# Shared keys and values projected from unnormalised rows with 1/rms as a column, and a new order of the side-bank work in the attention

### Which function is being tuned?

```python
def rmsnorm(x, g):
    xf = x.astype(jnp.float32)
    y = xf * lax.rsqrt(jnp.mean(xf * xf, axis=-1, keepdims=True) + EPS)
    return (y * g.astype(jnp.float32)).astype(x.dtype)

def shared_kv(h, g_kv, w_kv, g_fox_k, w_fg, b_fg):
    B, S, _ = h.shape
    hn = rmsnorm(h, g_kv)
    k, v = jnp.split(hn @ w_kv, 2, axis=-1)
    k = rmsnorm(k.reshape(B, S, FOX_HEADS, FOX_HEAD_DIM), g_fox_k)
    v = v.reshape(B, S, FOX_HEADS, FOX_HEAD_DIM)
    logf = jax.nn.log_sigmoid((hn @ w_fg + b_fg).astype(jnp.float32))
    return k, v, logf

# layer B (l = 1), q from its own rmsnorm(h, g_mix[1]) @ w_in[1]
#   logit[t,s] = q.k / 8 + f_q[t] - f_k[s], causal softmax, times v   (f: cumulative logf)
h = h + jnp.concatenate([tok, mo], axis=-1) @ w_out[l]
h = h + swiglu(rmsnorm(h, g_ffn[l]), w_gu[l], w_down[l])
```

### What was edited?

It has two parts.

In the shared-key stage the rows go to TensorE times the gain alone. The sum of squares of each token is made as a column (`column_sums`: tokens on the partitions, 32 matmuls with one column), turned into 1/rms (`rcol`), and ScalarE applies it as the per-partition scale of the copies out of PSUM; a third ScalarE pass makes the squares of the keys, which VectorE did. The product with the key gain goes from VectorE to GpSimd (`gained`), the cast of the keys from ScalarE to VectorE. Layer B's norms take the same 1/rms: four f32 matmuls spread the column over the partitions (`spread_rstd`), in place of eight squares on ScalarE and eight matmuls. The projection of a chunk stands ahead of the keys of the chunk two before, keys, values and small sums have PSUM banks of their own, the running sum of the gates is taken from the chunk before instead of by `lfsum`, and half of `w_kv` is loaded some stages earlier.

In the attention the transposes of the decode step leave `narrow_slot` and stand at the start of the next group of four blocks, and both halves of most output projections stand in one block or in two that follow each other at other places of the group.

```diff
...
+TINY = (2, 6)
...
-NSQ = {0: (0, 1, 4, 5), 1: (12, 13, 16, 17), 2: (20, 21, 24, 25)}
 NSUM = {0: 9, 1: 22, 2: 30}
 OPG = {(1, o): o for o in range(8)}
-OPG.update({(2, o): o * 3 // 2 for o in range(8)})
-OPG.update({(3, o): 2 * o for o in range(8)})
-OPS = {(J, g): o for (J, o), g in OPG.items()}
+OPG.update({(2, o): g for o, g in enumerate((0, 1, 2, 4, 5, 8, 10, 11))})
+OPG.update({(3, o): g for o, g in enumerate((0, 1, 3, 5, 7, 9, 11, 13))})
+WHOLE = {(J, n_ * (J + 1)) for J in (1, 2, 3) for n_ in (1, 2, 3)} | {(J, NSUM[J] // 4) for J in (1, 2)}
+OPS = {}
+for (J_, o_), g_ in OPG.items():
+    OPS[(J_, 4 * g_ + 1, 0)] = o_
+    OPS[(J_, 4 * g_ + (1 if (J_, g_) in WHOLE else 2), 1)] = o_
...
+        def column_sums(i, pool):
+            key = ("nc", i)
+            bk = B.take(pool, key)
+            w.wait_ge(*B.empty(key))
+            for kk in range(8):
+                w.wait_ge(*T.at("sq", (("kv", i), kk)))
+            for t in range(4):
+                for kk in range(8):
+                    mm = e.matmul(bk[:, t:t + 1], lhsT=XK[i][:, kk, t * 128:(t + 1) * 128], rhs=ones_b[:, 0:1],
+                                  start=kk == 0, stop=kk == 7)
+            mm.then_inc(*B.full(key))
...
+        def spread_rstd(J, pool):
+            key = ("nb", "mix", 1, J)
+            bk = B.take(pool, key)
+            w.wait_ge(*B.empty(key))
+            w.wait_ge(*T.at("rcol", J))
+            for t in range(4):
+                mm = e.matmul(bk[:, t * 128:(t + 1) * 128], lhsT=rcol[:, J * 4 + t:J * 4 + t + 1].to_broadcast([128, 128]),
+                              rhs=ident, start=True, stop=True)
+            mm.then_inc(*B.full(key))
...
-            for key, wt in ((("kk", i, t), wk), (("kv", i, t), wv), (("kf", i, t), wfg)):
-                bk = B.take(ALL, key)
+            for key, wt, pool in ((("kk", i, t), wk, (0,)), (("kv", i, t), wv, (1,)), (("kf", i, t), wfg, TINY)):
+                bk = B.take(ALL if i == 4 else pool, key)
...
-                    w.wait_ge(*T.at("lfsum", gc - 1))
-                    mm = e.matmul(bk[:, 0:8], lhsT=ones_f, rhs=lfsum[:, :], start=False, stop=True)
+                    w.wait_ge(*B.drained(("kc",) + KVCH[gc]))
+                    mm = e.matmul(bk[:, 0:8], lhsT=cst[:, C_E127:C_E127 + 128], rhs=fcum[:, gc - 1, :], start=False, stop=True)
...
+        def side_slot():
+            s = count["slot"]
+            count["slot"] += 1
+            step_bias(s, TINY)
+            step_values(s - 2)
+            step_transposes(s, (7,))
+            step_scores(s - 1, SIDE)
+
         for q in range(1, 19):
+            if q <= 16:
+                i, t = KVCH[q]
+                project(i, t)
+                if i < 3 and t == 2:
+                    column_sums(i + 1, TINY)
+                elif i == 3 and t == 0:
+                    spread_rstd(0, SIDE)
             if q >= 3:
                 keys(*KVCH[q - 2])
+                if KVCH[q - 2][1] == 3:
+                    tile_end(KVCH[q - 2][0])
             if q <= 16:
-                i, t = KVCH[q]
-                if t == 2:
-                    norm(NEXT[i])
-                project(i, t)
-            if q >= 3 and KVCH[q - 2][1] == 3:
-                tile_end(KVCH[q - 2][0])
-            if q <= 16:
-                slot()
+                side_slot()
...
+                if k % 4 == 0:
+                    step_transposes(count["slot"], SIDE)
+                for half in range(2):
+                    if (J, k, half) in OPS:
+                        out_part(J - 1, OPS[(J, k, half)], half, SIDE)
                 if turned(J, k) is not None:
                     turn(J, turned(J, k))
-                if k % 4 < 2 and (J, k // 4) in OPS:
-                    out_part(J - 1, OPS[(J, k // 4)], k % 4, SIDE)
                 if J < 3 and k == NSUM[J]:
-                    norm(("mix", 1, J + 1))
+                    spread_rstd(J + 1, SIDE)
...
+        def column_rstd(i):
+            key = ("nc", i)
+            w.wait_ge(*B.filled(key))
+            e.activation(out=rcol[:, i * 4:i * 4 + 4], in_=B.t(key)[:, 0:4], func=AF.Ln, scale=1.0 / D, bias=EPS).then_inc(*B.drain(key))
+            w.wait_ge(*B.drained(key))
+            e.activation(out=rcol[:, i * 4:i * 4 + 4], in_=rcol[:, i * 4:i * 4 + 4], func=AF.Exp, scale=-0.5).then_inc(*T.inc("rcol", i))
...
-            e.copy(out=(ktok_s if i == 4 else ktok2)[:, :], in_=B.t(kk_)[:, :]).then_inc(*B.drain(kk_))
+            if i == 4:
+                w.wait_ge(*B.filled(kv))
+                w.wait_ge(*stg_free(("sv", i, t)))
+                e.copy(out=stg_t(("sv", i, t))[:, 0:512], in_=B.t(kv)[:, :]).then_inc(*B.drain(kv))
+                w.wait_ge(*B.filled(kk_))
+                e.copy(out=ktok_s[:, :], in_=B.t(kk_)[:, :]).then_inc(*B.drain(kk_))
+            else:
+                r = rcol[:, i * 4 + t:i * 4 + t + 1]
+                w.wait_ge(*T.at("rcol", i))
+                w.wait_ge(*B.filled(kk_))
+                if q > 2:
+                    w.wait_ge(*T.at("kn", ("k",) + KVCH[q - 2]))
+                e.activation(out=ktoks[q % 2][:, :], in_=B.t(kk_)[:, :], func=AF.Identity, scale=r)
+                if q > 1:
+                    w.wait_ge(*T.at("kss", ("k",) + KVCH[q - 1]))
+                e.activation(out=ktmp2[:, :], in_=B.t(kk_)[:, :], func=AF.Square, scale=r).then_inc(*B.drain(kk_))
+                w.wait_ge(*B.filled(kv))
+                w.wait_ge(*stg_free(("sv", i, t)))
+                e.activation(out=stg_t(("sv", i, t))[:, 0:512], in_=B.t(kv)[:, :], func=AF.Identity, scale=r).then_inc(*B.drain(kv))
...
-                if J < 3 and k in NSQ[J]:
-                    q = NSQ[J].index(k)
-                    squares(("mix", 1, J + 1), B.filled(("ip", 1, J, CHUNKS[7])), range(2 * q, 2 * q + 2))
                 if J < 3 and k == NSUM[J]:
-                    norm_rstd(("mix", 1, J + 1))
+                    spread_slot(J + 1)
...
+        def scaled_rows(i, part=range(8)):
+            for kk in part:
+                w.wait_ge(*B.filled(("nc", i)))
+                e.tensor_scalar(out=XK[i][:, kk, :], in0=hT[i][:, kk, :], scalar1=vcol(V_GKV + kk), scalar2=None,
+                                op0=ALU.mult).then_inc(*T.inc("xn", (("kv", i), kk)))
...
+        def spread_rstd(J):
+            key = ("nb", "mix", 1, J)
+            s, before = SPREAD[J]
+            w.wait_ge(*B.filled(key))
+            if before is not None:
+                w.wait_ge(*before())
+            e.tensor_copy(out=rstds[s][:, :], in_=B.t(key)[:, :]).then_inc(*B.drain(key))
+
+        def spread_norm(J, part):
+            u = ("mix", 1, J)
+            src, dst, g, n = NORMS[u]
+            s = SPREAD[J][0]
+            w.wait_ge(*B.drained(("nb",) + u))
+            w.wait_ge(*(B.filled(("ip", 1, J - 1, CHUNKS[7])) if J else B.filled(("kf", 2, 3))))
             for kk in part:
                 e.scalar_tensor_tensor(out=dst[:, kk, 0:n], in0=src[:, kk, 0:n], scalar=vcol(g + kk), in1=rstds[s][:, 0:n],
                                        op0=ALU.mult, op1=ALU.mult).then_inc(*T.inc("xn", (u, kk)))
...
+                e.tensor_reduce(out=sm[:, 0:8], in_=h8(ktmp2), op=ALU.add, axis=AX.X).then_inc(*T.inc("kss", u))
+                w.wait_ge(*B.filled(("kf", i, t)))
+                w.wait_ge(*T.at("rcol", i))
+                e.scalar_tensor_tensor(out=sm[:, 24:32], in0=B.t(("kf", i, t))[:, 0:8], scalar=rcol[:, i * 4 + t:i * 4 + t + 1],
+                                       in1=vecs[:, V_BFG:V_BFG + 8], op0=ALU.mult, op1=ALU.add).then_inc(*B.drain(("kf", i, t)))
+                w.wait_ge(*B.drained(("kv", i, t)))
                 e.tensor_copy(out=Vp[i][:, t, :, 0:64], in_=h8(stg_t(("sv", i, t)))).then_inc(*T.inc("vp", (i, t)))
...
+                e.tensor_tensor(out=h8(ktoks[q % 2]), in0=h8(ktoks[q % 2]), in1=sm[:, 16:24].unsqueeze(2).to_broadcast([128, 8, 64]),
+                                op=ALU.mult).then_inc(*T.inc("kn1", u))
...
+        def cast_keys(q):
+            i, t = KVCH[q]
+            u = ("k", i, t)
+            w.wait_ge(*T.at("kn", u))
+            if q > 2:
+                w.wait_ge(*B.filled(("kt",) + KVCH[q - 2]))
+            e.tensor_copy(out=sq[q % 2][:, :], in_=stg_t(("sk", i, t))[:, 0:512]).then_inc(*T.inc("kb16", u))
...
+                if k % 4 == 0:
+                    step_keys(count["slot"])
+                if (J, k, 1) in OPS:
+                    out_proj(1, J - 1, [OPS[(J, k, 1)]])
                 if turned(J, k) is not None:
                     turn(J, turned(J, k))
-                if k % 4 == 1 and (J, k // 4) in OPS:
-                    out_proj(1, J - 1, [OPS[(J, k // 4)]])
-                if J < 3 and NSUM[J] < k <= NSUM[J] + 4:
-                    q = k - NSUM[J] - 1
-                    norm(("mix", 1, J + 1), range(2 * q, 2 * q + 2))
                 if k % 4 == 3:
                     narrow_slot()
                 if BLOCKS[J][k][1] == nk - 1:
                     normalised(J, BLOCKS[J][k][0])
```

(123 more changed lines are left out.)

29 lines of the change are left out of this document (2 added, 27 removed).

### Where does the old version spend its time?

One profiled execution on the slowest core, in us unless ns is written; L12 is line 12 of the kernel. 1 busy time (PEld: TensorE's weight loads), 2 busy tenths in 40 slices (PEclk: granted clock), 3 DMA queues, 4 the chain that ended last, 5 costly groups with the idle time before them and its releaser, 6 DMA issues.

```text
span 2241.5 us, 43273 instructions; the slowest of 8 cores (2219.4 to 2241.5 us)
## 1 busy us (share of the span) xinstructions
PE 1903.4 (85%) x15272; PEld 1008.4 (45%) x15272; DVE 984.2 (44%) x1978; ACT 880.1 (39%) x1641; POOL 459.9 (21%) x516
## 2 busy tenths in 40 slices
PE   4577877899899999957777787878879999998998
PEld 2333333455445545524443343534435555454655
DVE  2344444544345445545653333322245445445444
ACT  2243444511432342214446656666642432332211
POOL 0011222111022322222120121212213332320110
PEclk8678888999999999988887888888889999999999
DMA  9713333987667765576562142444548776763993
GB/s 210 176 30 42 48 43 44 142 122 96 93 93 120 105 101 89 87 107 127 114 129 29 29 59 30 68 68 68 78 66 125 110 111 103 115 95 57 184 156 76
DMA packets 188169, 209.80 MB, mean 94 GB/s; under 512 B 13132, under 2 KB 125900, under 8 KB 187963
## 3 DMA queue, kind: packets, MB, share of 16 engines
q0 software_dynamic: 173152, 175.29, 55.1%
q1 hardware_dynamic: 14811, 31.74, 4.1%
HBM read 360.69 MB, written 20.51 MB: 170 GB/s over the span
## 4 chain that ended last, share of the span: by engine, by line
PE 71%; DVE 8%; issue 7%; ACT 6%; DMA 4%; POOL 1%; DVEq 0%; ACTq 0%; another core or an unknown queue 0%; SPq 0%; POOLq 0%
PE bank L744 28%; PE bank L760 13%; PE bank L656 4%; PE bank L1026 3%; PE bank L722 3%; PE bank L884 3%; PE bank L496 2%; PE bank L476 2%; PE bank L959 2%; ACT rstd L1121 2%; DMA stg<-xp 2%; PE bank L977 2%; PE bank L623 2%; PE bank L1000 1%; DVE hT L1576 1%
## 5 line engine op out<-in xcount | busy, mean ns | idle before, releaser
L744 PE MATMUL bank<-xn,wgu 128*128 128x512 bf16 (+1 forms) x3520 | 668.2, 349 | 9.8 <-DVE biasb L1597 3.9
L744 PEld LDWEIGHTS bank<-xn,wgu 128*128 128x128 bf16 x3520 | 312.3, 98 | 332.8 <-issue 21.2
L1576 DVE TENSOR_TENSOR hT<-bank,hT 128x512 f32<-128x512 f32 (+1 forms) x560 | 321.7, 607 | 148.0 <-PE bank L1026 78.4
L760 PE MATMUL bank<-aT,wdn 128*128 128x512 bf16 (+1 forms) x1760 | 339.1, 350 | 15.2 <-DVE hT L1576 12.6
L1690 DVE TENSOR_TENSOR aT<-bank,sg 128x512 bf16<-128x512 f32 (+1 forms) x220 | 134.0, 611 | 482.7 <-PE bank L744 266.7
L2132 POOL DMA_INDIRECT Vr<-cv,idx x128 | 124.7, 974 | 710.0 <-PE bank L656 373.5
L760 PEld LDWEIGHTS bank<-aT,wdn 128*128 128x128 bf16 x1760 | 155.5, 98 | 180.0 <-issue 28.0
L1239 ACT ACTIVATE sg<-bank 128x512 f32<-128x512 f32 (+1 forms) x220 | 116.3, 533 | 273.1 <-PE bank L744 267.4
L1446 ACT ACTIVATE PT<-bank,biasJ 128x512 bf16<-128x512 f32 (+3 forms) x320 | 178.9, 623 | 103.5 <-PE bank L977 60.7
L2064 POOL DMA_DIRECT2D wgu<-w_gu x88 | 78.8, 902 | 347.9 <-PE bank L744 320.9
L1212 ACT ACT_TABLE_LOAD x55 | 70.6, 1283 | 166.8 <-DVE tmpS L1632 149.2
(11 more groups left out here) (253 smaller groups left out, 2187.4 us busy)
## 6 DMA issues: line engine op xcount, KB each, us to landing
wgu<-w_gu POOLq DMA_DIRECT2D x88, 512.0 KB, 10.9
wdn<-w_down POOLq DMA_DIRECT2D x20, 1024.0 KB
stg<-xp SPq DMA_DIRECT2D x16, 512.0 KB
y_p<-stg SPq DMA_DIRECT2D x16, 512.0 KB
wmkv<-w_mkv POOLq DMA_DIRECT2D x4, 1024.0 KB, 31.9
mks<-cmk POOLq DMA_DIRECT2D x16, 256.0 KB, 5.8
mvs<-cmv POOLq DMA_DIRECT2D x16, 256.0 KB, 4.9
Kr<-cmk POOLq DMA_DIRECT2D x16, 256.0 KB
```

The lines of the kernel that those rows point to most:

```text
L744: mm = e.matmul(bk[:, 0:n], lhsT=WGU[l][s][:, kk, half, jj * 128:(jj + 1) * 128], rhs=xn[i][:, kk, :], start=kk == 0, stop=kk == 7)
L760: mm = e.matmul(bk[:, 0:n], lhsT=wd[:, jj, c * 128:(c + 1) * 128], rhs=aT[AT[p][i]][:, jj, :], start=jj == 0, stop=jj == nj - 1)
L1576: e.tensor_tensor(out=hT[i][:, c, :], in0=B.t(key)[:, 0:n], in1=hT[i][:, c, :], op=ALU.add).then_inc(*B.drain(key))
```

### How long did it take before?

| what | value |
|---|---|
| time, median of 3 runs | 2249.06 us (2245.79 to 2264.34) |
| the profiled execution | 2243.07 us, span of its slowest core 2241.5 us |
| TensorE busy | 1903.4 us, 85% of the span |
| VectorE, ScalarE, GpSimd busy | 984.2, 880.1, 459.9 us |
| chain that ended last | TensorE 71%, VectorE 8%, issue 7%, ScalarE 6%, DMA 4% |
| shared keys, first to last projection (line 884) | 1007.6 to 1154.3 us |
| ScalarE squares for a norm (line 1132), 128x512 | 632 ns each, 32 of them between 1007 and 1166 us |
| VectorE on a chunk of keys, 128x512 f32 (lines 1865, 1880, 1884) | 703, 692, 693 ns each, 16 of each |
| product of a norm on VectorE (line 1513), f32 in, bf16 out | 745 ns each |

### What was predicted before the run?

It took no engine as full in the shared keys, their new chunk period as limited by matmuls that stay, and summed 5.7 + 19 + 10 + 1 = 36 us, from 2249 to 2213 us; it predicted 2214 us, range 2192 to 2238.

### Did it help?

New time over old: 0.9663, so faster.

The kernel after takes 2179.59 us (median of 4 runs) against 2247.43 us before; the ratio is 0.9663, 95% interval 0.9601 to 0.9724. The profiled execution took 2169.40 us. Executions in which one die ran at a lower clock than the other are left out of the ratios and of every later time; without the one of the kernel after, and with a fifth execution of it, its median is 2172.86 us.

A forecast was written before the change was run, and what follows sets the result against it.

The forecast's parts named there:

- the attention behind it: Attention: new filler order gives the side bank time to drain, 10 us gained; three norms lose eight ScalarE squares, 1 us.
- 25.8 us of waits: TensorE's attention waits: side bank 13.4, output projections 5.3, last keys at its start 7.1; 10 us counted, part comes back.
- The norms: Attention: three norms lose eight squares of 632 ns on ScalarE, off the path for the most part: 1 us gained.
- The shared keys: Shared-key stage: key chain off TensorE's path, lighter VectorE; chunk period 9.9 to about 8.7 us, 16 times 1.2: 19 us.
- The load: Before the shared keys: TensorE waits 23.1 us for `w_kv`; with one half earlier, wait ends at about 14 us, 5.7 gained.
- The feared way to the other side: Key chain: GpSimd's product waits for TensorE, keys and gathers late, 2 us more per chunk, 32 us; about 2270 us.

### Why was the prediction wrong?

It forecast 2214 us, range 2192 to 2238, as a sum of 5.7 us for the load of the key and value weights `w_kv`, 19 for the stage that makes the shared keys and 11 for the attention behind it. Measured were 2179.59 us, and by stages, as means over the cores, 10.3, 27.8 and 34.5 us gained, with 2.6 us lost later. The direction was right; the mis-sized term that weighs most is the attention's, 34.5 in place of 11 us.

**The main cause.** Most of the gain beyond the forecast came in the attention, where the new order of the fillers (decode transposes, output projections) left TensorE both less idle and longer at its upper clock. As means over all cores 119.1 us of the attention ran at a granted clock of 0.50 (1.2 GHz) before and 68.5 us after. On the four cores whose traces are complete in every kernel, the attention shrank by 32.8 us: 13.4 us were idle time (90.3 to 76.9), 3.9 us lighter matmuls of the norms (7.3 to 3.4 us on one core), and the other 15.6 us of TensorE's 19.5 us of busy time the same matmuls at a higher clock. With only the filler order put back the attention took 426.9 in place of 402.8 us and the kernel 2203.05 in place of 2172.86 us. The Trainium skill (TensorE: Matmul & The Clock Gate, Terms) values time at half rate at half its length; as an estimate by it, the 47.1 us less at 0.50 on those four cores would be 23.5 us. The trace shows less, 15.6 us, and the measurement decides.

**The failed step: the clock was held constant.** The prediction added up 25.8 us of waits (decode transposes 13.4, output projections 5.3, last keys 7.1), counted 10 us of them as gained, and put the clock at nothing without a reason, although the rows it used showed 0.86 and 0.87. The waits were sized about right: TensorE's idle time in the attention fell by 13.4 us, not counting the last keys, whose wait stands ahead of the first mark of the attention and went from 7.1 to 5.4 us on core 0. Part of the sum moved (on one core the wait before the transposes for VectorE went from 16.1 to 0.6 us, while those of values and output projections grew). The clock was the missing term, some 15.6 us. It follows the order of the fillers: with all of them back, TensorE was 12.0 us longer busy and 10.9 us longer idle on the four cores; with only the decode transposes back, the attention took 441.9 us with 140.4 us at the lower clock. There a window of 4 us with TensorE busy 1.76 us, cut by waits of 1.38, 0.87 and 1.29 us, stands right before 10.2 us at 0.50; in the kernel after, the same three waits are 0.50, 0.37 and 0.34 us. That the cluster of waits lowers the clock is read from such places and not shown: on another core of the kernel after the clock fell behind the short waits too, for 3.4 us, and matmuls added in one of the long waits did not settle it (442.8 us, with the two dies going opposite ways).

**The norms** (squares of ScalarE taken off, counted as 1 us): with the norms made by squares again the attention took 408.5 us, 5.7 us more, little above the spread between kernels with the same attention code (401.6 to 403.4). The reason was another than forecast: TensorE's idle time stayed the same, and 4.0 us of its 5.9 us more of busy time were its own eight matmuls of 512 columns for each norm. Of the 34.5 us, fillers and norms undone one at a time give 24.1 and 5.7; 4.7 us are left to their interplay or to the spread between runs.

**The shared keys** (19 us, projection first and a lighter VectorE): the direction held, the size was 27.8 us. With the older chunk's keys put ahead of the projection again the stage took 145.4 in place of 132.9 us, so the order is worth 12.5 us; the other 15.3 us no run takes apart. The time at clock 0.50 in the stage fell from 54.0 to 37.3 us, which the forecast had not counted.

**The load** (5.7 us, from landings at 14.0 and 19.7 us): the wait for `w_kv` fell from 21.6 to 16.4 us on core 0 and from 21.8 to 15.0 us as a mean over the cores, 6.8 us, near the forecast; why the first projection came another 3.5 us earlier stays open. With the whole of `w_kv` loaded late the mean wait was 21.9 us again and the mean span 6.5 us longer; the intervals of the run times overlap.

**The feared way to the other side** (GpSimd holding up keys and gathers, 2270 us): the product with the key gain took 1266 ns there, its waits were for VectorE's product ahead of it (23.7 us in 15 waits), and no wait of TensorE in that stage of core 0 was put down to it.

### What carries over to other kernels?

Where a stage shows a granted clock below 1.00, count its time at the lower clock beside its waits, and ask of every reordering whether it spreads TensorE's waits or gathers them: here the order alone made 24.1 us of the attention, half of it idle time and half busy time. The places shown suggest to keep fillers that share one PSUM bank well apart from each other's readers, and a filler's copy on VectorE behind the read that frees the accumulator for the next block. Moving half of such a reordering can be worse than none: the new places of the output projections with the old place of the transposes made the attention 15.0 us longer than the old places of both (441.9 against 426.9 us; 14.1 us on cores 0 to 3). And count a trace's matmuls against its weight loads before reading idle time from it: on the core of the page shown above 207 records were missing, and their time looked like waiting.

### What was not expected of the hardware?

- The clock fell without any long pause: in the case above no single wait was over 1.38 us. The kernels before and after both have four waits of up to 4.1 us for the queries in the attention, and differ by 50.6 us in their time at 0.50.
- The same stretch with the same waits (0.50, 0.37 or 0.38, and 0.34 us) kept the clock at 1.00 on one core and was followed by 3.4 us at 0.50 on another.
- A product by a per-partition scalar, f32 in and bf16 out, 128x512, took 477 ns on VectorE (line 1578), against 745 ns for the product with a second tensor that it replaced.
- On ScalarE a copy out of PSUM with a per-partition scale took 680 ns (line 1403), the plain copy before it 592 ns.
- The stretch behind the attention grew by 2.6 us (628.3 to 630.9) though its code is the same, and it was 630.7 to 632.7 us in every kernel with the new shared keys. Why stays open.
